# The order of the expert units in a mixture-of-experts stage: triples and pairs alternating, or all triples ahead of the last pairs

### What is the reference?

```python
D_MODEL, N_EXPERTS, TOP_K, D_EXPERT = 1024, 64, 8, 256

def _layer(x, s_wkv, s_shift, s_conv, p):
    mix, ... = _mixers(_rmsnorm(x, p['norm1_g']), s_wkv, s_shift, s_conv, p)
    h = x + mix
    y = h + _moe(_rmsnorm(h, p['norm2_g']), p)

def _moe(x, p):
    ...            # gate: (token, expert) weights, 8 of 64 not zero for a token
    def expert_block(args):
        xb, gb = args
        h = jax.nn.silu(jnp.einsum('td,edf->tef', xb, w_gate)) * jnp.einsum('td,edf->tef', xb, w_up)
        h = h * gb[..., None].astype(h.dtype)
        return jnp.einsum('tef,efd->td', h, w_down)
    ...
    shared = (jax.nn.silu(xf @ p['ws_gate']) * (xf @ p['ws_up'])) @ p['ws_down']
    return (routed + shared).astype(x.dtype).reshape(B, T, D)
```

### Which lines change?

The string of units is written in another order. There are still three fixed pairs in front, fourteen triples and eight more pairs. Before, the triples and pairs came as triple, triple, pair six times and then triple, pair twice; now all fourteen triples come first and the eight pairs last. What is derived from the string follows: which place in the order is a light one, and which experts share a unit.

```diff
--- before.py
+++ after.py
@@ -40,7 +40,7 @@
 SLOTS = 64
 STRIP = 32
 NSTATIC, NLIGHT = 6, 28
-UNITS = 'PPP' + 'TTP' * 6 + 'TP' * 2
+UNITS = 'PPP' + 'T' * 14 + 'P' * 8
 NU_E = len(UNITS)
 FIRST_OF = [sum(3 if k == 'T' else 2 for k in UNITS[:u]) for u in range(NU_E + 1)]
 assert FIRST_OF[-1] == NE and UNITS.count('T') * 2 == NLIGHT
```

### What does the profiler show before the change?

How to read it: one execution, slowest core, us unless ns; L and a number is a source line. 1 busy time by engine, 2 the same in 40 slices (tenths; PEclk the granted TensorE clock), 3 DMA queues, 4 the chain that set the end, 5 groups by cost and what they waited for, 6 DMA issues and landing times.

```text
span 1014.5 us, 19304 instructions
## 1 busy us (share of the span) xinstructions
PE 915.6 (90%) x7879; PEld 552.0 (54%) x7879; DVE 495.6 (49%) x1030; ACT 230.0 (23%) x478; POOL 243.7 (24%) x280
## 2 busy tenths in 40 slices
PE   4999999999999997779999999978889978798995
PEld 4878877887787777536744434323333333233332
DVE  2148857885787487885624333313322323222325
ACT  3231134113411351244111212111211112111213
POOL 0039904960794099100100000000000000000000
PEclk9999999999999999979999999979989989898999
DMA  8643134214412408139688999999999999999961
GB/s 242 188 125 94 36 122 144 62 44 138 126 55 84 139 2 291 27 145 420 273 340 343 394 419 420 419 420 420 418 419 420 419 420 420 420 419 421 420 281 44
DMA packets 76598, 265.11 MB, mean 261 GB/s; under 512 B 12799, under 2 KB 44097, under 8 KB 51656
## 3 DMA queue, kind: packets, MB, share of 16 engines
q1 hardware_dynamic: 72791, 254.16, 64.7%
q0 software_dynamic: 3712, 9.64, 2.5%
HBM read 263.29 MB, written 5.89 MB: 265 GB/s over the span
## 4 chain that ended last, share of the span: by engine, by line
PE 60%; DMA 19%; SPq 9%; DVE 7%; ACT 2%; issue 2%; DVEq 0%; POOLq 0%; ACTq 0%
PE bank L1368 58%; DMA big<-in_w_up 17%; SPq L403 8%; ACT big L1665 2%; DMA big<-in_w_in 1%; PE bank L637 1%; DVE big L1955 1%; DVE big L2008 1%; DVE big L2012 1%; ACT L1665 1%; DMA big<-xg,big 0%; DVE big L920 0%; DVE big L1203 0%; PE bank L700 0%; SPq L467 0%
## 5 line engine op out<-in xcount | busy, mean ns | idle before, releaser
L1368 PE MATMUL bank<-big 64*64 64x64 f32 (+8 forms) x7422 | 858.5, 377 | 78.2 <-DMA big<-in_w_up 42.5
L1368 PEld LDWEIGHTS bank<-big 64*64 64x64 f32 (+5 forms) x7422 | 498.0, 142 | 421.0 <-issue 348.0
L1665 ACT ACTIVATE big<-bank 128x512 f32<-128x512 f32 (+8 forms) x277 | 118.9, 458 | 622.5 <-PE bank L1368 471.0
L1209 POOL DMA_INDIRECT big<-xg,big x25 | 25.0, 998 | 508.2 <-PE bank L637 402.8
L2154 POOL TENSOR_SCALAR big<-big 128x256 f32<-128x256 f32 x120 | 128.2, 1069 | 0.4
L1072 DVE TENSOR_TENSOR big<-big,bank 128x256 f32<-128x256 f32 x25 | 10.6, 422 | 216.1 <-ACT big L1665 216.1
L2166 POOL TENSOR_TENSOR big<-big 128x256 f32<-128x256 f32 x120 | 87.6, 730 | 0.3
L1955 DVE SCALAR_TENSOR_TENSOR big<-big 128x256 f32<-128x256 f32 x120 | 74.7, 623 | 4.1
L1120 DVE TENSOR_TENSOR big<-big,bank 128x512 f32<-128x512 f32 x100 | 68.7, 688 | 12.6 <-PE bank L1368 11.1
L1013 DVE TENSOR_SCALAR big<-bank 128x1 uint32<-128x1 f32 x25 | 4.0, 159 | 114.1 <-PE bank L1368 114.1
L1665 ACT ACTIVATE big<-big 128x272 f32<-128x272 f32 (+9 forms) x109 | 49.9, 502 | 41.5 <-DVE big L1890 11.3
(11 more groups left out here) (156 smaller groups left out, 360.1 us busy)
## 6 DMA issues: line engine op xcount, KB each, us to landing
big<-in_w_gate SPq DMA_DIRECT2D x64, 1024.0 KB, 22.9
big<-in_w_up SPq DMA_DIRECT2D x64, 1024.0 KB, 27.2
big<-in_w_down SPq DMA_DIRECT2D x64, 1024.0 KB, 27.9
big<-in_w_in SPq DMA_DIRECT2D x29, 1024.0 KB, 5.4
big<-in_w_out SPq DMA_DIRECT2D x2, 2048.0 KB, 12.0
big<-in_state_wkv SPq DMA_DIRECT2D x32, 64.0 KB, 2.2
out_wkv_s<-big SPq DMA_DIRECT2D x32, 64.0 KB, 3.9
big<-in_x_prompt SPq DMA_DIRECT2D x2, 512.0 KB, 3.5
```

The costliest lines, as they stand in the source:

```text
L1209: pool.indirect_dma_start(out=x[0:n, :], out_offset=None, in_=xg, in_offset=bass.IndirectOffsetOnAxis(ap=idxu[0:n, col:col + 1], axis=0), ...
L1368: return nc.tensor.matmul(out_, lhsT=lhsT, rhs=rhs, start=start, stop=stop)
L1665: return nc.scalar.activation(out_, in_, f, **kw)
```

### How fast was the old version?

| | before |
|---|---|
| median of 3 runs | 1019.37 us |
| the profiled execution | 1016.32 us |
| its span | 1014.5 us |
| TensorE busy | 915.6 us (90%) |
| VectorE busy | 495.6 us (49%) |
| ScalarE busy | 230.0 us (23%) |
| GpSimd busy | 243.7 us (24%) |
| mean granted clock of TensorE | 0.964 |
| bytes moved by DMA | 265.11 MB |

### What was expected?

The mixed order was taken as DMA-bound throughout, only its last two units at TensorE's pace. Grouped, 5 us for the TensorE-bound tail and 3 us for a late wait sum to +8 us: 1027 us, range 1021 to 1033.

### Did it help?

The edit hardly moved the run time (+0.44%).

With all triples ahead of the eight pairs the kernel takes 1024.3 us (median of 6 runs, 1023.37 to 1024.84) against 1019.81 us before (6 runs, 1017.78 to 1021.03): a ratio of 1.0044, 95% interval 1.0031 to 1.0057. It is 4.5 us slower.

The account below looks back on a forecast made before the run.

Parts of the forecast that it names:

- a bottleneck that changes hands at the end: Eight pairs at the end: 17.14 us of TensorE against 16.2 us of DMA each, so that part becomes bound by TensorE.
- The stream of weights was said to end when it did before: Triples: still bound by DMA, slots free early enough to keep the queue full, so the stream's end does not move.
- The main term: Last triple's up weights land 115 us earlier, at 851; nine TensorE units and the same ending give 1019.6 us, 5 us more.
- price of a gather: Row gathers in the DMA stream: 1.25 us each at about 420 GB/s.
- the check that two triples and a pair come to 63.7 us: Mixed order: DMA time of two triples and a pair, 63.7 us, against landings 63.8 us apart, so bound by DMA.
- The step that failed: Second late pair waits for its second expert: 14 transfers and two gathers, 37.5 us, against 34.3 us of TensorE, 3 us more.

Follow-up runs that it names:

- short pairs: All triples first, the eight late pairs leaving out two of eight contraction slices in gate and up, loads whole: 1015.58 us, 0.9973 of the kernel before.

### Why was the prediction right, and which of its terms was not there?

The time was forecast as 1027 us, 8 us more, in a range of 1021 to 1033; it is 1024.3 us, 4.5 us more.

**The main cause: a bottleneck that changes hands at the end.** The kernel works on the experts in units of two (pairs) or three (triples), and two resources serve each unit: DMA brings its weights and rows, TensorE multiplies. The first five of the late pairs need 17.25 us of TensorE each (the last three 16.3 us) and bring about 16.0 us of DMA (six transfers of 2.5 us, and a gather of some 0.4 MB, 1.0 us at 420 GB/s). A triple needs 17.12 us of TensorE and brings 23.4 us of DMA; it took 23.8 us. Mixed two to one, as before the change, DMA sets the pace of both, and the 1.2 us by which a pair's TensorE work exceeds its DMA disappear in the slack of the neighbouring triples. With eight pairs in a row behind the triples nothing absorbs them, and the kernel takes 1024.3 us where it took 1019.8 us. This is shown from both sides. With a quarter of the late pairs' gate and up work left out, the order with all triples first fell from 1024.3 to 1015.6 us, level with the mixed order under the same cut (1017.0 us). With half of the late pairs' down weights not loaded it stayed at 1023.7 us, while the mixed order fell to 1002.1 us, 16.5 us below the kernel before as timed beside it (1018.6 us).

**The stream of weights was said to end when it did before.** It does, within what two traces can tell: the queue moves 418 to 422 GB/s all through the triples, and its bytes are done at 982.5 us against 981.6 us. But the trace of before is of an execution 3.5 us faster than the median, so no more than that is known of the stream's end. TensorE's pauses in the triples bring its granted clock down, to 0.83 on average from 680 to 740 us. These are the two levels in turn, as four microseconds each behind the last landing (the moment when a transfer is reported complete) show (columns: stretch, TensorE, its weight loads, VectorE, ScalarE, GpSimd, clock, DMA share, GB/s):

```profile
855.00:859.00 4.00, 4.00 (x24) 1.12 (x20) 0.00 (x0) 0.00 (x0) 0.00 (x0) 0.50 1.01 416
859.00:863.00 4.00, 4.00 (x40) 1.20 (x36) 0.00 (x0) 0.00 (x0) 0.00 (x0) 1.00 1.01 422
```

A clock of 0.50 is 1.2 GHz, after 4.3 us in which TensorE stood idle, and 1.00 is 2.4 GHz. The Trainium skill, "TensorE: Matmul & The Clock Gate", section "What's actually happening", names the same two levels for an idle and a busy array; the trace agrees. In the triples the lower clock cost the stream nothing: with the clock at 0.83, DMA still moved 419 GB/s.

**The main term: the last triple's weights land 115 us earlier and seven more units stand behind them, +5 us.** The last landings that TensorE waits for are at 854.18 us with all triples first and at 966.08 us before, 111.9 us apart, or 113.3 us once the 1.4 us are taken out by which the later trace was late before the first triple. The 115 us were 43 transfers (107.4 us) and six gathers at 1.25 us. That price of a gather is the part that was off: 128 rows of 4 KB would be 0.52 MB, but the kernel gives places without a token an index past the last row, and the six gathers behind the landing moved 2.48 MB, 0.41 MB and 1.0 us each. These are the weights' queue and the gathers' queue from 854.18 to 1000 us (packets, MB, share of the DMA engines):

```profile
q1 hardware_dynamic: 7013, 51.00, 84.2%
q0 software_dynamic: 868, 2.48, 4.3%
```

With 5.9 us for the six gathers the sum gives the measured 113.3 us. From the landing to the end of the span it took 167.8 us against 48.4 us, 119.4 us more, where the sum had 7 x 17.14 = 120.0 us. Here deviations cancel: the unit behind the landing took 0.7 us longer than its counterpart before (its first matmuls in the chain 13.45 against 12.72 us), five pairs took 17.25 us and three 16.3 us. So the term is +6.1 us by the traces, where the sum had 5.1 and the medians say 4.5; the differences are of the size of the scatter between runs.

The same price of a gather stood behind the check that two triples and a pair come to 63.7 us against 63.8 us measured. Their three gathers moved 1.13 MB, 1.1 us less than priced, and about 1 us was added by a landing that fell further behind the bytes (below), so that agreement was partly luck.

**The step that failed: 3 us for a wait of the second late pair.** Its second expert's weights were put at fourteen transfers and two gathers, 37.5 us, behind the landing at 854.18, and TensorE was to want them after 34.3 us. No such wait is in the trace. From 854 us on the only wait for weights is the one of 4.3 us that this landing ends:

```profile
PE bank L1368 <- DMA big<-in_w_up: 4.3, 1, 4.3
```

Two sizes in the step were off. First, the weights came 2.1 us sooner. Their issue, and the time in us from that issue to the landing, are

```profile
864.33 0.38 SPq L403 DMA_DIRECT2D big<-in_w_up  x1
big<-in_w_up SPq DMA_DIRECT2D x1, 1024.0 KB, 25.3
```

so they landed at 889.6 us, 35.5 us behind the landing at 854.18. In these 35.5 us (854.18 to 889.7) the two queues moved

```profile
q1 hardware_dynamic: 1992, 14.51, 98.3%
q0 software_dynamic: 148, 0.35, 2.6%
```

The weights are nearly the fourteen transfers (14.68 MB), but only one gather's rows are there, 0.35 MB in place of 1.05 MB: the second gather was issued at 887.46 us and had hardly begun. That is 1.7 of the 2.1 us.

Second, TensorE came 2.6 us later. The first unit after a wait starts at the lower clock: its gate and up took 9.4 us (854.3 to 863.7), where the same work takes about 6.8 us at the full clock (an estimate: eight steps of 0.85 us, since pairs with two steps fewer took 15.54 in place of 17.25 us). The second late pair's gate and up therefore began near 891.1 us (886.6, and 4.5 us for the work ahead of them as measured with short pairs), 1.5 us after its weights had come.

With this step left out the sum gives 1024.9 us (1019.81 + 5.1), and 1024.3 was measured; with the gathers at their measured size as well it gives 1025.9 us, so being within 0.6 us is partly luck. The wait is real where TensorE is a little faster: with the short pairs the second late pair waits 0.4 us for up weights and 2.4 us for down weights.

**A landing is no mark in the stream's bytes.** This did not decide the outcome, as it nearly cancels between two landings, but it matters to whoever reckons from a landing to the stream's end. From 854.18 to 1000 us the trace has

```profile
854.18:1000.00 145.82, 145.68 (x736) 58.55 (x737) 45.65 (x92) 23.93 (x49) 5.95 (x6) 0.98 0.89 368
```

that is 53.7 MB, of which 51.00 MB are on the weights' queue, while the 51 transfers behind the landed one are 53.48 MB: 2.48 MB of them, 2.4 transfers' worth, had been moved by then. The Trainium skill, "DMA: Bandwidth & Descriptors", section "Why a DMA increments its semaphore by 16 and not by 1", says that one transfer runs on up to 16 engines that finish independently, and that the semaphore counts them. A landing is then the slowest engine's. The 2.48 MB agree with that; no run here singles out the engines.

### What carries over to other kernels?

Where a stream of loads and an engine run in step over items of two kinds, compare the two resources for each kind, not only in the mean: 17.25 against 16.0 us in one kind and 17.12 against 23.4 us in the other. If the bottleneck differs between the kinds, spread them evenly; grouped, each group pays its own maximum and the slack of the other is lost. That was measured here for one grouping, the DMA-bound kind first, at 4.5 us of 1020, and with a ring of six experts; the reverse order and other depths of the ring were not run. To find the price of a tail, start at the last landing that an engine waits for, take the stream's bytes between it and the same landing of the other order for its place in time (as the trace counts them, not as the shape of a gather suggests), and add the engine's own time for all that follows, the slow start after the wait included.

### What did the runs show of the hardware beyond that?

With SyncE's queue kept full, TensorE's waits for a 1 MB transfer ended when 1.4 to 2.5 MB of the transfers behind it had already been moved: 1.50 MB at 664.49 us and 2.48 MB at 854.18 us in the kernel with all triples first (123 and 51 transfers stand behind these), 1.41 MB at 759.50 us and 2.29 MB at 966.08 us in the kernel before (86 and 8 transfers). So a sum from a landing to the end of the stream is off by 3 to 6 us at 420 GB/s, and a sum between two landings by the difference of the two. In both traces landings fell further behind while the bytes kept their rate. Over the eight triples from 664.49 to 854.18 us that is 0.98 MB, 2.3 us or 0.3 us a triple (an estimate from these figures), about what lies between the 23.4 us of a triple's bytes and the 23.7 us between its landings.

A unit of two experts and one of three take TensorE nearly the same time, although the triple issues twice the matmuls in gate, up and down. The chain has, for a triple among triples and for a pair among pairs,

```profile
577.95 15.49 PE bank L1368 x118
...
886.63 15.63 PE bank L1368 x70
```

and 1.6 us of turns beside each. The triple's 48 more instructions cost no time, so its strips of 32 rows must run side by side four at a time, where a pair's strips of 64 rows run two at a time; this is inferred from the times alone.
